# One spreading matmul for two heads, masks on diagonal blocks, and the z products in steps, in an SSM scan

**Profile.** One profiled execution on the slowest core, in us unless ns is written; L12 is line 12 of the kernel. 1 busy time (PEld: TensorE's weight loads), 2 busy tenths in 40 slices (PEclk: granted clock), 3 DMA queues, 4 the chain that ended last, 5 costly groups with the idle time before them and its releaser, 6 DMA issues.

```text
span 1847.6 us, 24765 instructions
## 1 busy us (share of the span) xinstructions
PE 1766.2 (96%) x9553; PEld 1519.8 (82%) x9553; DVE 1232.4 (67%) x1409; ACT 868.3 (47%) x1056; POOL 77.0 (4%) x122
## 2 busy tenths in 40 slices
PE   7999999979999999999799999999998799989998
PEld 6888899867888888888678888987886687878887
DVE  5666798544766676666757666885557474567675
ACT  5443566643534453436535444754335433444433
POOL 0000001220000000000200000001000000000000
PEclk9999999968999999999799999999999899999999
DMA  6555455313555555554225555453552264436552
GB/s 225 192 192 192 146 185 175 104 57 114 175 190 185 199 173 193 184 181 150 74 69 181 184 184 195 160 183 133 186 183 92 92 202 144 177 97 235 199 187 91
DMA packets 213089, 298.27 MB, mean 161 GB/s; under 512 B 12373, under 2 KB 168602, under 8 KB 213018
## 3 DMA queue, kind: packets, MB, share of 16 engines
q1 hardware_dynamic: 213018, 297.30, 48.2%
HBM read 296.21 MB, written 1.05 MB: 161 GB/s over the span
## 4 chain that ended last, share of the span: by engine, by line
PE 89%; DVE 5%; ACT 3%; issue 2%; POOL 1%; DMA 1%; SPq 0%; DVEq 0%; POOLq 0%; ACTq 0%
PE PS L437 25%; PE PS L443 13%; PE PS L338 11%; PE PS L339 11%; PE PS L393 7%; PE PS L357 4%; PE PS L428 2%; PE PS L430 2%; PE PS L429 2%; PE PS L332 1%; PE PS L334 1%; PE PS L333 1%; ACT whi L316 1%; PE PS L967 1%; PE PS L678 1%
## 5 line engine op out<-in xcount | busy, mean ns | idle before, releaser
L321 DVE TENSOR_TENSOR wlo<-raw,whi 128x2048 fp32r<-128x2048 f32 (+1 forms) x284 | 642.0, 2263 | 183.1 <-ACT whi L316 182.5
L316 ACT ACTIVATE whi<-raw 128x2048 fp32r<-128x2048 f32 (+1 forms) x284 | 536.0, 1889 | 443.5 <-PE PS L443 313.6
L437 PE MATMUL PS<-XT,whi 128*128 128x512 f32 x2016 | 506.8, 394 | 4.9 <-DVE XT L740 3.5
L437 PEld LDWEIGHTS PS<-XT,whi 128*128 128x128 f32 x2016 | 368.2, 190 | 74.5 <-issue 4.0
L443 PEld LDWEIGHTS PS<-XT,wlo 128*128 128x128 f32 x2016 | 274.4, 191 | 19.1 <-DVE wlo L321 0.3
L443 PE MATMUL PS<-XT,wlo 128*128 128x256 f32 x2016 | 281.3, 283 | 0.0
L339 PE MATMUL PS<-whi,aTl 128*128 128x512 f32 x400 | 156.3, 391 | 0.0
L338 PE MATMUL PS<-whi,aTh 128*128 128x512 f32 x400 | 156.2, 390 | 0.0
L338 PE MATMUL PS<-whi,XT 128*128 128x512 f32 (+2 forms) x320 | 125.9, 395 | 1.2 <-ACT V L1886 1.1
L339 PE MATMUL PS<-whi,XT 128*128 128x512 f32 (+2 forms) x320 | 123.0, 386 | 0.0
L577 ACT ACTIVATE aTh<-ff_a 128x512 fp32r<-128x512 f32 x50 | 31.6, 631 | 170.5 <-PE PS L393 162.1
(11 more groups left out here) (407 smaller groups left out, 2296.6 us busy)
## 6 DMA issues: line engine op xcount, KB each, us to landing
raw<-in_w_in SPq DMA_DIRECT2D x112, 512.0 KB, 4.4
raw<-in_ffn_w_gate SPq DMA_DIRECT2D x88, 512.0 KB, 4.2
raw<-in_ffn_w_up SPq DMA_DIRECT2D x88, 512.0 KB, 4.2
raw<-in_ffn_w_down SPq DMA_DIRECT2D x88, 512.0 KB, 4.1
raw<-in_ssm_w_in SPq DMA_DIRECT2D x48, 512.0 KB, 4.5
raw<-in_w_ffn_in SPq DMA_DIRECT2D x44, 512.0 KB, 4.2
raw<-in_w_ffn_out SPq DMA_DIRECT2D x22, 512.0 KB, 4.1
raw<-in_ssm_w_out SPq DMA_DIRECT2D x16, 512.0 KB, 4.0
```

The costliest lines, as they stand in the source:

```text
L316: act.activation(whi[s][:, 0:size], raw[s][:, 0:size], ACT.Copy).then_inc(hi_done, 1)
L321: dve.tensor_tensor(wlo[s][:, 0:size], raw[s][:, 0:size], whi[s][:, 0:size].bitcast(FP32), ALU.subtract).then_inc(lo_done, 1)
L437: return pe.matmul(o, whi[n % SLOTS][:, sl], XT[:, k, :, :].rearrange("p a n -> p (a n)"), start=(k == 0), stop=False)
```

**Timings so far.**

| | before |
|---|---|
| time, median of 3 runs | 1852.17 us (1850.27 to 1853.15) |
| time of the profiled execution | 1849.32 us |
| span of the profiled execution | 1847.6 us |
| TensorE busy over the span | 1766.2 us (96%) |
| VectorE busy, ScalarE busy | 1232.4 us (67%), 868.3 us (47%) |
| TensorE clock granted, mean of the span | 0.972 of full speed |
| from 326 to 425 us: VectorE in the two `mix` products (8 groups), in `zs` by `grstd`, in `dxs`, in `zs` by `dxs` | 15.1, 9.1, 5.5, 5.5 us |
| from 326 to 425 us: VectorE in `wlo`, ScalarE in `whi` (6 blocks) | 15.0, 11.4 us |
| from 326 to 425 us: ScalarE in the exponentials, in table loads | 27.9, 7.6 us |
| TensorE idle ahead of L428, released by VectorE's convolution, whole span | 2.0 us |

**Computes.**

```python
def mamba2_mixer(h, w_in, conv_w, conv_b, dt_bias, a_log, d_skip, norm_w, w_out):
    proj = h @ w_in
    z = proj[..., :D_INNER]                                # 2048 columns
    xbc = proj[..., D_INNER:D_INNER + CONV_DIM]            # 4096 columns
    dt = proj[..., D_INNER + CONV_DIM:]                    # 32 columns
    xbc = jax.nn.silu(causal_depthwise_conv(xbc, conv_w, conv_b))
...
    dt = softplus(dt + dt_bias); a = -exp(a_log)
...
        acs = jnp.cumsum(dtc * a, axis=1)
        seg = acs[:, :, None] - acs[:, None, :]
        decay = jnp.exp(jnp.where(mask, seg, -jnp.inf))
        cb = jnp.einsum("blgn,bsgn->blsg", cc, bc)
        y_diag = jnp.einsum("blsg,blsgr,bsgrp->blgrp", cb, decay, xdt)
...
    y = y + d_skip[:, :, None] * xs
    g = y * silu(z)
    g = g * rsqrt(mean(g * g over the group's 256 columns) + EPS) * norm_w
    return g @ w_out
```

**Modification.** The running sums are laid out by rank in the group, zero for the heads of other ranks, so that a weight column that picks the whole group writes two heads with one matmul of 512 columns (and all four heads' second half with one more). The masks are added after them, 128 columns a head only, where a block is on the diagonal. The z products are cut into 4 steps a block and laid out over the scan as `Z_STEPS` says: 4 steps ahead of the scan, 4 behind `scores(0)`, then 3, 3, 2, 3, 3, 2 behind `outputs(0)` to `outputs(5)`. `turn(0)` and its scaling go ahead of `outputs(7)`. ScalarE and VectorE take the new order: `mix` of the next group goes ahead of the gating of this one, the splits behind it. The convolution uses the PSUM banks in another order. Constants are made at the start of the kernel.

```diff
-        aTh = sb("aTh", [P, 2 * SEQ], FP32R, align=LINE)
-        aTl = sb("aTl", [P, 2 * SEQ], FP32R, align=LINE)
+        aT = sb("aT", [P, 2, 2 * SEQ], FP32R, align=LINE)
+        aTh, aTl = aT[:, 0, :], aT[:, 1, :]
...
+        FEATURE_BANK = (2, 1, 0, 3)
         def features(i):
 
             if i == 0:
                 return PS[:, 2:4, 0:SEQ]
-            return psD[:, i % 4, :].rearrange("p (c n) -> p c n", c=2)
+            return psD[:, FEATURE_BANK[i % 4], :].rearrange("p (c n) -> p c n", c=2)
...
-        acs = aTh[0:2 * SSM_HEADS, 0:SEQ]
-        acs_hi, acs_lo = acs[0:SSM_HEADS, :], acs[SSM_HEADS:2 * SSM_HEADS, :]
+        by_rank = aT[0:2 * SSM_HEADS, :, :].rearrange("p a (r n) -> p (a r) n", n=SEQ)
...
+        pick = sb("pick", [2 * SSM_HEADS, SSM_HEADS], where=ssm_ctx)
+        of_group = sb("of_group", [2 * SSM_HEADS, SSM_G], FP32R, where=ssm_ctx)
+        of_rank = sb("of_rank", [SSM_HEADS, SSM_R], where=ssm_ctx)
...
+        SEG2 = psD[:, 0, :]
+        Z_BANKS = [psD[:, 1, :], psD[:, 2, :]]
+        Z_STEPS = [0, 4, 8, 11, 14, 16, 19, 22, 24]
+        Z_AHEAD = [4, 5, 6, 7, 8, 8, 9, 10, 10]
...
-            def z_block(k):
-                q, h = k // 2, k % 2
-                if h == 0:
-                    pe.wait_ge(*((A["z"], q) if q > 1 else (A["tap"], 14)))
-                mul_rows(pe, nz + k, 0, 4 * h, 4, 512, [psD[:, t, :] for t in range(NT)], h == 0, h == 1)
+            def z_steps(slot):
+
+                step = Z_STEPS[slot]
+                while step < Z_STEPS[slot + 1]:
+                    k, s0 = 2 + step // 4, step % 4
+                    s1 = min(4, s0 + Z_STEPS[slot + 1] - step)
+                    q, h = k // 2, k % 2
+                    if h == 0 and s0 == 0:
+                        pe.wait_ge(*((A["z"], q) if q > 1 else (A["tap"], 14)))
+                    mul_rows(pe, nz + k, 0, 4 * h, 4, 512, Z_BANKS, h == 0, h == 1, part=range(s0, s1))
+                    step += s1 - s0
...
-                    z_block(2)
-                if i == 2:
-                    pe.wait_ge(A["tap"], 1)
+                    z_steps(0)
+                if i == 3:
                     pe.wait_ge(A["z"], 1)
                 if 1 <= i < NXB:
-                    if i >= 4:
-                        pe.wait_ge(A["tap"], i - 3)
-                    mul_features(pe, nx + i, psD[:, i % 4, :])
+                    if i >= 3:
+                        pe.wait_ge(A["tap"], max(i - 3, 1))
+                    mul_features(pe, nx + i, psD[:, FEATURE_BANK[i % 4], :])
...
-                for b, width in ((psG[:, 0, :], SEQ), (psG[:, 1, :], SEQ), (psD[:, 3, :], P)):
-                    pe.matmul(b.rearrange("p (r n) -> p r n", n=width), ident_r[:, :],
-                              masked[:, 0:width].unsqueeze(1).to_broadcast([P, 512 // width, width]),
-                              start=True, stop=False)
-                for r in range(SSM_R):
-                    h = g * SSM_R + r
-                    both = pick[:, h:h + 1].to_broadcast([2 * SSM_HEADS, P])
-                    for o, q0 in ((psG[:, r // 2, (r % 2) * SEQ:(r % 2 + 1) * SEQ], 0), (psD[:, 3, r * P:(r + 1) * P], P)):
-                        pe.matmul(o, both, acs[:, q0:SEQ], start=False, stop=r % 2 == 1 if q0 == 0 else r == 3)
+                heads = of_group[:, g:g + 1].to_broadcast([2 * SSM_HEADS, P])
+                for o, sums in ((psG[:, 0, :], by_rank[:, 0:2, :]), (psG[:, 1, :], by_rank[:, 2:4, :]),
+                                (SEG2, by_rank[:, :, P:SEQ])):
+                    pe.matmul(o.rearrange("p (r n) -> p r n", n=sums.shape[-1]), heads, sums, start=True, stop=False)
+                for o in (psG[:, 0, :].rearrange("p (r n) -> p r n", n=SEQ)[:, :, 0:P],
+                          psG[:, 1, :].rearrange("p (r n) -> p r n", n=SEQ)[:, :, 0:P],
+                          SEG2.rearrange("p (r n) -> p r n", n=P)):
+                    pe.matmul(o, ident_r[:, :], masked[:, 0:P].unsqueeze(1).to_broadcast([P, o.shape[1], P]),
+                              start=False, stop=True)
...
-            scores(0)
-            z_block(3)
-            for g in range(SSM_G):
-                if g + 1 < SSM_G:
-                    scores(g + 1)
-                outputs(g)
-                if g + 4 < 8:
-                    z_block(g + 4)
...
-            turn(0)
+            scores(0)
+            z_steps(1)
+            for g in range(SSM_G):
+                if g + 1 < SSM_G:
+                    scores(g + 1)
+                else:
+                    pe.wait_ge(A["e_done"], SSM_G)
+                    turn(0)
+                outputs(g)
+                if g < 6:
+                    z_steps(2 + g)
...
+            def high(g):
+                act.wait_ge(A["gt"], g + 1)
+                for c in range(2):
+                    k = 2 * g + c
+                    act.activation(gTh[:, k, :], psG[:, g % 2, c * SEQ:(c + 1) * SEQ], ACT.Copy,
+                                   scale=cols[0][:, 112 + k:113 + k]).then_inc(A["gh"], 1)
+
             for g in range(-1, SSM_G):
-                hi_upto(act, at, nz + min(g, 5) + 5)
                 if g + 1 < SSM_G:
                     act.wait_ge(A["b"], g + 2)
                     if g >= 0:
@@ -1079,27 +1098,24 @@
                         h = (g + 1) * SSM_R + r
                         act.activation(decay[:, r * SEQ:(r + 1) * SEQ], psG[:, r // 2, (r % 2) * SEQ:(r % 2 + 1) * SEQ],
                                        ACT.Exp, bias=hcol[:, 1, 0, h:h + 1])
-                        m = act.activation(decay[:, HALF + r * P:HALF + (r + 1) * P], psD[:, 3, r * P:(r + 1) * P],
+                        m = act.activation(decay[:, HALF + r * P:HALF + (r + 1) * P], SEG2[:, r * P:(r + 1) * P],
                                            ACT.Exp, bias=hcol[:, 1, 1, h:h + 1])
                     m.then_inc(A["e_done"], 1)
+                else:
+                    high(0)
+                hi_upto(act, at, nz + Z_AHEAD[g + 1])
                 if g >= 0:
                     act.wait_ge(A["yz"], g + 1)
                     for t in range(NT):
                         act.activation(sq_junk[:, t, :], zs[:, t, g * 256:(g + 1) * 256], ACT.Square,
                                        accum_out=gss[:, g, t:t + 1]).then_inc(A["sq"], 1)
-                k = g + 4
-                if k < 8 and k % 2:
-                    act.wait_ge(block_used, nz + k + 1)
-                    q = k // 2
-                    act.activation(zs[:, :, q * 512:(q + 1) * 512], psD[:, 0:2, :], ACT.Silu)\
-                       .then_inc(A["z"], 1)
-            for g in range(SSM_G):
+                if g in (-1, 2, 5):
+                    q = (g + 4) // 3
+                    act.wait_ge(block_used, nz + 2 * q + 2)
+                    act.activation(zs[:, :, q * 512:(q + 1) * 512], PS[:, 1:3, :], ACT.Silu).then_inc(A["z"], 1)
+            for g in range(1, SSM_G):
                 hi_upto(act, at, no + g + 1)
-                act.wait_ge(A["gt"], g + 1)
-                for c in range(2):
-                    k = 2 * g + c
-                    act.activation(gTh[:, k, :], psG[:, g % 2, c * SEQ:(c + 1) * SEQ], ACT.Copy,
-                                   scale=cols[0][:, 112 + k:113 + k]).then_inc(A["gh"], 1)
+                high(g)
...
-                own.link(dve.tensor_copy(acs_hi[:, :], hrow[:, H_ACS, :]))
-                dve.tensor_tensor(acs_lo[:, :], hrow[:, H_ACS, :], acs_hi[:, :].bitcast(FP32), ALU.subtract)\
-                   .then_inc(A["dta"], 1)
+                for r in range(SSM_R):
+                    m = dve.tensor_scalar(by_rank[0:H, r, :], hrow[:, H_ACS, :], of_rank[:, r:r + 1], None, ALU.mult)
+                own.link(m)
+                for r in range(SSM_R):
+                    m = dve.scalar_tensor_tensor(out=by_rank[H:2 * H, r, :], in0=hrow[:, H_ACS, :],
+                                                 scalar=of_rank[:, r:r + 1], in1=by_rank[0:H, r, :].bitcast(FP32),
+                                                 op0=ALU.mult, op1=ALU.subtract)
+                m.then_inc(A["dta"], 1)
...
+            def low(g):
+                dve.wait_ge(A["gh"], 2 * g + 2)
+                for c in range(2):
+                    k = 2 * g + c
+                    m = dve.scalar_tensor_tensor(out=gTl[:, k, :], in0=psG[:, g % 2, c * SEQ:(c + 1) * SEQ],
+                                                 scalar=cols[0][:, 112 + k:113 + k], in1=gTh[:, k, :].bitcast(FP32),
+                                                 op0=ALU.mult, op1=ALU.subtract)
+                m.then_inc(A["gl"], 1)
+
             for g in range(-1, SSM_G):
                 gs = slice(g * 256, (g + 1) * 256)
-                lo_upto(dve, at, nz + min(g, 5) + 5)
+                if g + 1 < SSM_G:
+                    if g >= 0:
+                        dve.wait_ge(A["y"], g + 1)
+                    dve.wait_ge(A["e_done"], g + 2)
```

(58 more changed lines are left out.)

**Outcome.** Change in run time: -1.1%.

| | before | after |
|---|---|---|
| time, median | 1851.44 us (1850.27 to 1853.15, 4 runs) | 1829.74 us (1827.93 to 1831.28, 4 runs) |
| ratio after to before | | 0.9886, 95% interval 0.9873 to 0.9898 |
| time and span of the profiled execution | 1849.32, 1847.6 us | 1827.93, 1826.2 us |
| TensorE busy, mean granted clock | 1766.2 us, 0.972 | 1751.2 us, 0.982 |

What follows compares the result with a forecast made beforehand. TensorE was taken as the bound: 58 us of full-clock work plus 5 of stalls against 89.1 gains 26; the projection's first block adds 2, bank and VectorE terms about cancel. Sum about 27, so 1825 us, range 1818 to 1838.

Steps and rivals of the forecast that it cites:

- TensorE sets the end: Where the change acts, the scan: TensorE bounds the time; 89.1 us from group 1's scores to the output projection become 63.
- a filled scan runs at full clock: From group 1's scores to the output projection: at full clock TensorE's work takes 58 us, before stalls are added.
- Scores of about 2.0 us a group: Scores in the scan: 1.75 us of masks and sums become some 1.15, so scores take about 2.0 us.
- 5 us of stalls: Scan: 5 us of TensorE waits added to 58 us, most in groups 6 and 7, which have no z.
- VectorE's load: Scan: VectorE's products, splits and waits for the root take some 7.3 us a group, against 8 us of TensorE work.
- The moved PSUM bank gives back up to 2 us: Convolution: the moved PSUM bank saves up to 2 us of waits.
- The 2 us for the output projection's first block: Output projection's first block: it no longer runs at half clock, a gain of 2 us more.
- on the longer VectorE work at the projection's start: Projection's start: longer VectorE work loses about as much as the moved PSUM bank gives back, up to 2 us.

**Why the prediction was right, and where it missed.**

**The main cause.** The kernel is faster since TensorE hardly waits any more in the second half of the scan and so keeps its clock there. From the scores of group 1 to the end of the output projection's first high products the time fell from 95.5 to 73.1 us; TensorE's idle time in it fell from 13.5 to 5.2 us, which is 8.3 us, and the time at half clock (1.2 GHz) from 44.4 to 10.2 us. At half clock TensorE was busy for 32.7 us before and 8.6 us after; by the estimate that such work takes half as long at full clock, that saved another 12 us. The rest, some 2 us, is less work in the scores. The idle time alone doesn't set the time at half clock: with only the new order it was 5.8 us, close to the changed kernel's, and the clock was half for 30.7 us, since its first wait of over 2 us ended at 381.6 us and the changed kernel's at 394.6 us.

Three parts of the change do it, and they cover for one another. With the new order of the engines alone (`mix` of the next group ahead of the gating, the first turn ahead of the last outputs; the PSUM banks are the new ones too) the stretch took 85.0 us, with order and lighter scores 79.5, with order and z steps 75.2, with lighter scores and z steps 78.6, with all three 73.1. Taken away alone, z steps cost 6.4 us, the order 5.5 and the lighter scores 2.1, 14.0 in all of 22.4; the other 8.4 us are lost only when several are missing. These are readings of one execution each. No run had the z steps alone or the lighter scores alone, and none took the order apart, so which piece of it does most stays open.

**The forecast that TensorE sets the end, and that a filled scan runs at full clock, held.** Up to 387 us TensorE idled 0.76 us and the clock was whole. The forecast was a gain of 27 us, to 1825 us; the kernel took 1829.7 us, 21.7 us less. The direction and the mechanism were right; terms of the sum were off.

- **Scores of about 2.0 us a group.** They took 2.2. Masks and sums went from 1.75 us not to 1.15 but to 0.88 + 0.67 = 1.55. A group as a whole got 0.4 us shorter, as the run with the scores of before shows (9.40 us against 9.00): the B-C products behind them, whose code is unchanged, give the other 0.2. About 0.2 x 7 = 1.4 us were missed.
- **5 us of stalls.** Their length was right (0.76 + 2.92 + 1.50 = 5.2 us), and so was the place of most of it, the groups with no z. The reason given was VectorE's load, 7.3 us a group against 8 us of TensorE work (VectorE was busy 49.1 us in the stretch, 6.1 a group). The longest wait ended with ScalarE's exponentials, and half of the idle time went away with the table loads of ScalarE, so that the number 5 fits is in part luck. The step of the sum that failed is that it went on at full clock behind the waits. After the wait of 2.9 us the clock was half for 10.2 us: the work up to the projection, 394.5 to 403.4 us less the wait of 1.5, is 7.4 us that would have taken 3.7. With the silu's table loads taken out of ScalarE's chain the waits fell to 2.6 us, the time at half clock to 6.8 us and the stretch by 3.5 us.
- **"The moved PSUM bank gives back up to 2 us".** The scan started 3.7 us later instead, at 326.9 us. VectorE is busy without a break there, and laying the sums out by rank costs it 2.8 us instead of 0.7. TensorE's wait moved from the convolution's sum to the weight split behind it and grew from 2.0 to 4.0 us, and in this execution the clock fell for 3.4 us after it. With those operations moved four steps later the wait was 1.1 us and the scan started at 323.7 us. The kernel with whole z blocks had much the same wait, 4.3 us, without the fall, and started at 325.0 us, 1.9 us earlier. With the table loads left out and with the order of before the waits were 3.8 and 3.7 us, the clock was half for 6.8 us, and the scan started at 326.9 and 327.2 us. So the start is later where the clock fell, but not in proportion, and how much of the 3.7 us is the clock's stays open. With the old scores and the new bank order the waits were 1.9 us, against 2.0 before, and the scan started at 323.2 us, so the bank order by itself gave back next to nothing.
- **The projection's start.** The 2 us for the output projection's first block came (420.60 to 427.04 us before, 403.37 to 407.74 after: 6.4 and 4.4 us). The loss of about 2 us "on the longer VectorE work at the projection's start" came too if the input projection is meant, where the sums are laid out by rank, and with what followed it was 3.7 us. At the output projection's start no wait stands.

From there to the end the kernels differ only in the banks of another convolution, and the changed one took 2.1 us less. The prediction had no such term. 1.6 us of it are a clock that fell behind a wait of 2.02 us in the one execution and did not behind 2.01 us in the other. In six variants of the changed kernel, whose code is the same there, that stretch took 1418.6 to 1424.7 us, so these 2.1 us can't be told from the variation of one code. That they fell on the side of the forecast is luck.

ScalarE's part can be read beside the Trainium skill. "ScalarE: Activation LUTs", section "What ACT_TABLE_LOAD costs", states about 1283 ns for the load and about 1380 ns of drain for each switch. Here the load took 1.28 us, as it says. But in the changed kernel a silu ended at 364.11 us, the load began at 364.13 and the first exponential at 365.43: no drain is seen between these busy neighbours. The two switches of a silu cost 2.6 us here, where an estimate from the section's figures is 5.3.

**What to carry to other kernels.**

When an engine in a fixed pattern of stages runs out of filler work, price the rest of the pattern with its waits and at the lower clock. What the clock adds doesn't follow from the idle time alone: by the estimate that work takes half as long at full clock, 5.2 us of waits came with 4 us of it in the changed kernel, 13.5 us with 16 before, and 5.8 us with 13 where only the order was new and the waits began earlier. Such a stretch can be mended by filling it, by shortening the wait's chain or by lighter work, and the parts overlap, so take them away one by one and also test them alone before adding up. Operations that prepare a cheaper form are better put where no other engine waits behind them: 2 us of them on a VectorE with no gap moved TensorE's start of the scan by 3.7 us in one profile, though moving them away did not change the time beyond its interval.

**What the runs showed of the hardware.**

The clock's answer to the same idle time was not the same in two executions. TensorE in the second block's latent projection, kernel before, from the timeline:

```profile
859.15 0.52 PE L338 MATMUL PS<-whi,cTh 128*128 128x512 f32 x1 [2.02 <-DVE cTl L1534]
859.48 0.61 PE L339 MATMUL PS<-whi,cTl 128*128 128x512 f32 x1
859.89 0.63 PE L338 MATMUL PS<-whi,cTh 128*128 128x512 f32 x1
```

and in the changed kernel:

```profile
839.86 0.50 PE L338 MATMUL PS<-whi,cTh 128*128 128x512 f32 x1 [2.01 <-DVE cTl L1562]
840.20 0.39 PE L339 MATMUL PS<-whi,cTl 128*128 128x512 f32 x1
840.43 0.40 PE L338 MATMUL PS<-whi,cTh 128*128 128x512 f32 x1
```

Starts are 0.41 us apart in the first and 0.23 us in the second. The same is seen in the convolution, over 257 to 262 us, behind waits of 4.0, 4.3 and 3.8 us: in the changed kernel, with whole z blocks, and with the table loads left out. The columns are the stretch and its length, busy us (instructions) of PE, PEld, DVE, ACT and POOL, then granted clock, DMA share and GB/s:

```profile
257.00:262.00 5.00, 4.64 (x26) 4.67 (x27) 4.93 (x9) 2.16 (x2) 0.00 (x0) 0.66 0.68 208
```

```profile
257.00:262.00 5.00, 5.00 (x42) 5.00 (x43) 4.93 (x9) 2.44 (x2) 0.00 (x0) 1.00 0.68 210
```

```profile
257.00:262.00 5.00, 5.00 (x25) 5.00 (x25) 4.93 (x8) 2.44 (x2) 0.00 (x0) 0.50 0.69 213
```

The Trainium skill, "TensorE: Matmul & The Clock Gate", section "Part 1: The HAM clock gate (the "warmup" mystery)", says that the window in which activity is judged runs freely, so that the point of a change depends on where in it the work lands. The rows above agree with that, though they don't rule out another cause. Executions of one kernel differ by some microseconds, and the longer ones had the lower mean clock: the kernel before ranged from 1848.87 us (0.972) to 1853.57 us (0.969), and the one with the scores of before from 1828.44 us (0.983) to 1834.29 us (0.978). That the waits cause these differences is likely by the rows above, and not shown.
